# Row factor of the rms-norms applied at PSUM eviction, and one stream of weight units, in a two-block transformer kernel

## The chip, the cores and the metric

One core of a Trainium2 chip runs the whole program. The metric is the device time of one execution in microseconds; of several runs the median is given. Engines are named as the profile does: PE is TensorE, PEld its weight loads, DVE VectorE, ACT ScalarE, POOL GpSimd, SP the engine that issues the weight transfers.

## What is computed

256 tokens of width 1024 pass through two layers of a first block, a final rms-norm, and two layers of a second block. All products are fp32 in accuracy.

```python
def rms_norm(x, g):
    xf = x.astype(jnp.float32)
    y = xf * lax.rsqrt(jnp.mean(xf * xf, axis=-1, keepdims=True) + NORM_EPS)
    return (y * g.astype(jnp.float32)).astype(x.dtype)

def swiglu(x, w1, w2):
    gu = x @ w1
    g, u = gu[..., :D_FF], gu[..., D_FF:]
    return (jax.nn.silu(g) * u) @ w2
```

A layer of the first block is x + swiglu/2 (ffn0, hidden width 2816), then a hybrid mixer, then x + swiglu/2 (ffn1), each behind an rms-norm. The mixer multiplies the normed x by one wide matrix and feeds three branches: a gated linear recurrence (pa, with a 4-tap convolution and gates lr and li), latent attention with 8 heads (pb; queries and keys uq, uk, uv), and a convolution of 31 taps over 512 channels (pc) with a layer-norm. Three sigmoid gates weigh the branches' products (A, B, C), their sum goes through an output matrix (O). A layer of the second block is attention of several kinds over 24 heads (mixer2), whose output is normed before it is added to x, and a gated feed-forward with a causal 3-tap convolution of the hidden values (ffn2), normed the same way.

## The kernel before

Activations lie transposed: x is 8 tiles of 128 features x 256 tokens. To keep fp32 accuracy with fp32r matmuls each operand is split in a high and a low part, and a product is three matmuls of 128x128x256 (L570 to L576: w_hi by x_hi, w_hi by x_lo, w_lo by x_hi).

Weights come in units of 16 blocks of 128x128 (2048 columns; 1408 for half a down tile of a feed-forward, 1536 for most of mixer1's). For each unit SP issues a transfer into one of RAW_SLOTS=2 raw buffers (L535), ACT copies it rounded into w_hi (`split_hi`, L550), DVE subtracts that from the raw into w_lo (`split_lo`, L556), and PE waits for it. There are SPLIT_SLOTS=4 slots of w_hi and w_lo, and the code splits AHEAD=3 units ahead of the step it is at. The engines' instruction streams are in program order, with semaphores between them, so the place of a split in each engine's stream is fixed by hand: in the feed-forwards each step calls `split_next()`, in the mixers `split.until(unit)` (L565).

An rms-norm goes in this order: ACT squares each tile of x (L647), POOL adds the squares (L654), PE sums over the partitions with a matrix of ones (`norm_pe`, L607; in the second block `norm_pe_direct`, L616), ACT takes Ln and Exp(-0.5) (`norm_act_root`, L625, L627; a table load goes ahead), DVE multiplies x by gain and factor (L639), ACT makes h_hi of it (L633) and DVE h_lo. `first_products` (L578) then runs the high products of the next stage's first unit tile by tile.

ffn0, ffn1 (`ffn_pe` L661, `ffn_act` L701, `ffn_dve` L736): 22 up units, each filling one PSUM bank (gate half and value half) with 48 matmuls. Per unit ACT does silu from PSUM (L707), the next w_hi, and hid_hi (L710); DVE multiplies silu by the other half (L742), does the next w_lo, and hid_lo (L745). Eight down tiles of 66 matmuls follow, each two units, and DVE adds them to x (L759).

mixer1 (`mixer1_pe` L848, `mixer1_act` L945, `mixer1_dve` L1098) runs a list of steps: pa, pb, pc and the gates lr/li, latent norm, uq/uk/uv, then the 8 heads (S scores with the softmax helpers L800 to L837, T transposes, V values) interleaved with the 8 A tiles, then B, C and O. Its wide convolution is 31 taps for each of four channel tiles, spread over DVE's stream (`convolve`, L1110). For A, B and C both ACT (L1046 the gate's tanh, L1055 the split) and DVE (L1220 to L1244) do the tile first and split the next weights last. PE writes gate and branch product of one tile into the two halves of a bank. In C the order is gate, y_b, product (L1227), sum (L1233), m_hi (L1052), m_lo (L1242).

ffn2 (`ffn2_act` L1603, `ffn2_dve` L1654): per up unit ACT writes the last tap of both halves into silu and conv from PSUM (L1617, L1618), splits w_hi, makes hid_hi of the unit before (L1611), and does silu in place (L1624); DVE adds the two other taps of both halves (L1670), splits w_lo, makes hid_lo of the unit before (L1660) and multiplies (L1679):

```python
                last.then_inc(work.freed["v"].sem, 1)
                split_next()
                if j:
                    low_part(j - 1, more)
                dve.wait_ge(*silu2_ready(l, more + (j + 1)))
```

The norm behind mixer2 and ffn2 (`post_norm_dve`, L1585) scales the output before it is added to x. The engine programs (L1734 to L1893) loop over the layers of each block, so that each layer begins with its own squares and its own first splits.

## Time and profile before

| | us |
|---|---|
| median of 3 runs | 2339.92 |
| lowest and highest | 2333.58, 2339.92 |
| span of the profiled execution | 2346.1 |
| PE busy in it | 2101.0 |
| DVE busy | 1373.0 |
| ACT busy | 1154.1 |
| POOL busy | 89.1 |

The times come from executions without the profiler, the span from one with it. PE's busy time includes matmuls at half clock. Busy is no measure of what bounds a stage: the windows and time lines are. In a time line each row gives the start in us from the span's start, the length, the operation with its line, and in brackets how long the engine had been idle and what released it. Lengths of pipelined operations overlap a little, so start to start is the cost in a chain.

### The profile page before, as it was taken

To read this page: it belongs to the slowest core of one execution; us is meant where nothing else is said; L and a number is where in the kernel's file an instruction comes from. 1 tells how busy PE (TensorE), PEld (TensorE's weight loads), DVE (VectorE), ACT (ScalarE), POOL (GpSimd) and SP (SyncE) were. 2 spreads that over 40 slices of the span, in tenths; PEclk is the share of its full clock that TensorE was granted. 3 is DMA by queue.
4 is the path that set the end of the run, shared out by engine and by line. 5 is a ranking of instruction groups with operands and counts; after the bars stand their busy time and mean duration, and the time that the engine had idled before them with its cause. 6 is when DMAs were issued, how large, how long until landed. Compare 5 with 4: busy or idle time off the path is not lost.

```text
span 2346.1 us, 42047 instructions
## 1 busy us (share of the span) xinstructions
PE 2101.0 (90%) x15528; PEld 1971.9 (84%) x15528; DVE 1373.0 (59%) x2003; ACT 1154.1 (49%) x1793; POOL 89.1 (4%) x96
## 2 busy tenths in 40 slices
PE   5999978889998999977889996989899978898998
PEld 5999967879998999967879996855899968558998
DVE  5545698655545545698655535653587365536863
ACT  5444644454435445644544436445565354556653
POOL 5000000000000000000000000000100000000000
PEclk9999989899999999989989998975999989769999
DMA  5545333344454555323435444410354435003543
GB/s 177 186 164 188 141 99 109 123 174 165 177 184 159 179 171 179 135 95 108 146 138 197 157 147 149 173 45 1 125 181 164 136 137 190 19 19 129 182 165 116
DMA packets 53845, 330.03 MB, mean 141 GB/s; under 512 B 5969, under 2 KB 6481, under 8 KB 28497
## 3 DMA queue, kind: packets, MB, share of 16 engines
q1 hardware_dynamic: 53712, 328.34, 40.4%
q8 instruction: 74, 1.21, 0.2%
q14 instruction: 59, 0.48, 0.1%
HBM read 327.27 MB, written 1.05 MB: 140 GB/s over the span
## 4 chain that ended last, share of the span: by engine, by line
PE 66%; DVE 10%; ACT 9%; DVEq 7%; issue 5%; DMA 3%; ACTq 1%; SPq 0%
PE bank L574 19%; PE bank L576 18%; PE bank L575 18%; ACT w_hi L550 3%; DMA raw<-in_w 3%; DVE w_lo L556 2%; DVEq L1104 2%; DVE conv L1110 2%; PE bank L1378 1%; DVEq L805 1%; PE bank L1369 1%; PE bank L1365 1%; PE bank L1364 1%; DVEq L1232 1%; PE bank L585 1%
## 5 line engine op out<-in xcount | busy, mean ns | idle before, releaser
L556 DVE TENSOR_TENSOR w_lo<-raw,w_hi 128x2048 fp32r<-128x2048 f32 (+2 forms) x360 | 715.5, 1990 | 498.9 <-ACT w_hi L550 495.6
L574 PE MATMUL bank<-h_hi,w_hi 128*128 128x256 f32 x3008 | 865.1, 288 | 6.9 <-DVE w_lo L556 5.0
L575 PE MATMUL bank<-h_lo,w_hi 128*128 128x256 f32 x3008 | 858.0, 285 | 0.0
L576 PE MATMUL bank<-h_hi,w_lo 128*128 128x256 f32 x3008 | 857.4, 285 | 0.0
L550 ACT ACTIVATE w_hi<-raw 128x2048 fp32r<-128x2048 f32 (+2 forms) x360 | 599.9, 1668 | 245.7 <-DMA raw<-in_w 225.9
L574 PEld LDWEIGHTS bank<-h_hi,w_hi 128*128 128x128 f32 x3008 | 584.5, 194 | 9.7 <-DVE w_lo L556 5.7
L575 PEld LDWEIGHTS bank<-h_lo,w_hi 128*128 128x128 f32 x3008 | 584.5, 194 | 1.0
L576 PEld LDWEIGHTS bank<-h_hi,w_lo 128*128 128x128 f32 x3008 | 583.9, 194 | 0.0
L574 PE MATMUL bank<-hid_hi,w_hi 128*128 128x256 f32 x1056 | 298.0, 282 | 6.7 <-DVE conv L1670 6.7
L576 PE MATMUL bank<-hid_hi,w_lo 128*128 128x256 f32 x1056 | 298.4, 283 | 0.0
L575 PE MATMUL bank<-hid_lo,w_hi 128*128 128x256 f32 x1056 | 298.4, 283 | 0.0
L574 PEld LDWEIGHTS bank<-hid_hi,w_hi 128*128 128x128 f32 x1056 | 199.8, 189 | 7.1 <-issue 7.1
L576 PEld LDWEIGHTS bank<-hid_hi,w_lo 128*128 128x128 f32 x1056 | 199.7, 189 | 0.0
L575 PEld LDWEIGHTS bank<-hid_lo,w_hi 128*128 128x128 f32 x1056 | 199.5, 189 | 0.0
L707 ACT ACTIVATE silu<-bank 128x256 f32<-128x256 f32 x88 | 33.8, 384 | 273.1 <-PE bank L576 273.1
L1110 DVE SCALAR_TENSOR_TENSOR conv<-glu,vec,conv 128x256 f32<-128x256 f32 x240 | 107.0, 481 | 9.8
L742 DVE TENSOR_TENSOR hid<-silu,bank 128x256 f32<-128x256 f32 x88 | 37.0, 420 | 121.6 <-ACT silu L707 121.6
L647 ACT ACTIVATE sq<-x 128x256 f32<-128x256 f32 (+1 forms) x88 | 35.5, 416 | 140.1 <-DVE x L759 88.1
L812 ACT ACTIVATE probs<-probs,row 128x128 f32<-128x128 f32 x64 | 25.7, 401 | 143.2 <-DVE row L807 143.0
L585 PE MATMUL bank<-h_hi,w_hi 128*128 128x256 f32 x112 | 39.9, 373 | 43.7 <-ACT h_hi L633 43.7
L654 POOL TENSOR_TENSOR acc<-sq 128x256 f32<-128x256 f32 x11 | 8.1, 736 | 1813.8 <-ACT sq L647 1813.8
L1670 DVE SCALAR_TENSOR_TENSOR silu<-bank,vec,silu 128x255 f32<-128x255 f32 x88 | 42.4, 482 | 54.7 <-ACT conv L1618 48.4
(325 smaller groups left out, 2809.7 us busy)
## 6 DMA issues: line engine op xcount, KB each, us to landing
raw<-in_w SPq DMA_DIRECT2D x196, 1024.0 KB, 4.8
raw<-in_w SPq DMA_DIRECT2D x96, 704.0 KB, 4.1
raw<-in_w SPq DMA_DIRECT2D x52, 768.0 KB, 4.2
raw<-in_w SPq DMA_DIRECT2D x12, 512.0 KB, 3.5
raw<-in_w SPq DMA_DIRECT2D x4, 576.0 KB, 3.8
x<-in_x SPq DMA_DIRECT2D x1, 1024.0 KB, 4.9
out<-x SPq DMA_DIRECT2D x4, 256.0 KB, 2.3
const<-in_const SPq DMA_DIRECT2D x1, 548.0 KB, 3.5
```

The costliest lines, as they stand in the source:

```text
L550: act.activation(w_hi[:, s % SPLIT_SLOTS, 0:n], raw[:, s % RAW_SLOTS, 0:n], ACT.Copy).then_inc(st.hi_ready.sem, 1)
L556: dve.tensor_tensor(w_lo[:, s % SPLIT_SLOTS, 0:n], raw[:, s % RAW_SLOTS, 0:n], w_hi[:, s % SPLIT_SLOTS, 0:n].bitcast(F32), ALU.subtract).t ...
L574: pe.matmul(out, hi, x_hi, start=start, stop=False)
L575: pe.matmul(out, hi, x_lo, start=False, stop=False)
L576: return pe.matmul(out, lo, x_hi, start=False, stop=stop)
L585: pe.matmul(out, w_hi[:, s % SPLIT_SLOTS, at], h_hi[:, k], start=k == 0, stop=False)
L647: act.activation(sq[:, parity], src, ACT.Square).then_inc(nm.sq_ready.sem, 1)
L707: act.activation(silu[:, parity], bank[:, 0:T], ACT.Silu).then_inc(silu_ready.sem, 1)
L742: dve.tensor_tensor(hid[:, parity], silu[:, parity], bank[:, T:2 * T], ALU.mult).then_inc(work.freed["v"].sem, 1)
L1104: dve.drain()
L1110: last = dve.scalar_tensor_tensor(conv[:, t], glu[:, t, j:j + T], w, conv[:, t], ALU.mult, ALU.add)
L1670: last = dve.scalar_tensor_tensor(part, out[:, half * T:half * T + T - back], wcol(more + j, half, 2 - back), part, ALU.mult, ALU.add)
```

## The change

The diff has these parts.

1. The factor r of an rms-norm is no longer applied ahead of the products. As soon as a tile of x is final, ACT writes x times gain, rounded, into h_hi (`raw_high`) and DVE the rest into h_lo (`raw_low`). `first_products` now takes both first units of the next stage and both their halves: 64 high matmuls tile by tile, then (or, in the second block, after everything) the sum of squares, then 32 low ones. r goes to `rinv`, and DVE multiplies by it when it takes a bank out of PSUM: into `scaled` (128x512) in the feed-forwards, in place of ACT's reading of PSUM; for pa, pb, pc, the gate halves of A, B, C, and mixer2's f. Biases are added in further instructions. mixer2's values (va, vb) are scaled per token by ACT.
2. All weight units of all layers form one stream. The loops over layers are unrolled, splitting goes on over layer and block boundaries, and feed-forwards split FFN_AHEAD=4 units ahead. Before each root ahead of a feed-forward, `split.until(...)` asks for its first four units.
3. In mixer1 the split of the next weights stands ahead of A, B and C in ACT's and DVE's streams, and m_lo of a C tile is made in the step of the next. In ffn2 `low_part(j - 1)` of DVE stands ahead of the taps, `high_part(j - 1)` of ACT stays behind the split.
4. Tables of positions are computed on POOL, constants and vectors are loaded at other places of SP's stream, and the order of mixer2's steps changes a little.

```diff
+FFN_AHEAD = 4
...
-MIX2_ORDER = [("f", 0), ("f", 1), ("R", 0), ("f", 2), ("R", 1), ("f", 3), ("R", 2), ("f", 8), ("R", 3), ("va", 0),
+MIX2_ORDER = [("f", 0), ("f", 1), ("f", 2), ("R", 0), ("f", 3), ("R", 1), ("f", 8), ("R", 2), ("va", 0), ("R", 3),
...
+LAYER1_AT = [l * len(UNITS1) for l in range(DEPTH)]
+LAYER2_AT = [DEPTH * len(UNITS1) + l * len(UNITS2) for l in range(DEPTH)]
...
-        def first_products(pe, nm, l, m, outs):
...
+        def first_products(pe, nm, work, l, m, groups, stat):
+
+
+            outs = [(work.out(g)[:, half * T:half * T + T], s, half) for g, s in groups for half in range(2)]
             for k in range(KT):
                 pe.wait_ge(*nm.h_hi_ready(l, KT * m + k + 1))
-                for out, s, block in outs:
-                    at = slice((block + k) * P, (block + k + 1) * P)
-                    pe.matmul(out, w_hi[:, s % SPLIT_SLOTS, at], h_hi[:, k], start=k == 0, stop=False)
-                    pe.matmul(out, w_lo[:, s % SPLIT_SLOTS, at], h_hi[:, k], start=False, stop=False)
-            for k in range(KT):
-                pe.wait_ge(*nm.h_ready(l, KT * m + k + 1))
-                for out, s, block in outs:
-                    at = slice((block + k) * P, (block + k + 1) * P)
-                    pe.matmul(out, w_hi[:, s % SPLIT_SLOTS, at], h_lo[:, k], start=False, stop=k == KT - 1)
+                for out, s, half in outs:
+                    at = slice((half * KT + k) * P, (half * KT + k + 1) * P)
+                    pe.matmul(out, w_hi[:, s % SPLIT_SLOTS, at], h_hi[:, k], start=k == 0 and half == 0, stop=False,
+                              skip_group_check=half == 1)
+                    pe.matmul(out, w_lo[:, s % SPLIT_SLOTS, at], h_hi[:, k], start=False, stop=False, skip_group_check=half == 1)
+            stat()
+            for n, (out, s, half) in enumerate(outs):
+                for k in range(KT):
+                    if n == 0:
+                        pe.wait_ge(*nm.h_ready(l, KT * m + k + 1))
+                    at = slice((half * KT + k) * P, (half * KT + k + 1) * P)
+                    last = pe.matmul(out, w_hi[:, s % SPLIT_SLOTS, at], h_lo[:, k], start=False, stop=k == KT - 1,
+                                     skip_group_check=half == 1)
+                if half:
+                    last.then_inc(work.done_sem.sem, 1)
...
+            act.activation(into[:, 0:width], into[:, 0:width], ACT.Exp, scale=-0.5).then_inc(nm.std_ready.sem, 1)
...
+        def raw_high(act, nm, t, gain):
+
+            act.activation(h_hi[:, t], x[:, t], ACT.Identity, scale=gain).then_inc(nm.h_hi_ready.sem, 1)
+
+        def raw_low(dve, nm, l, m, t, gain):
+
+            dve.wait_ge(*nm.h_hi_ready(l, t + (KT * m + 1)))
+            dve.scalar_tensor_tensor(h_lo[:, t], x[:, t], gain, h_hi[:, t].bitcast(F32), ALU.mult,
+                                     ALU.subtract).then_inc(nm.h_ready.sem, 1)
...
+        def by_r(n):
+            return rinv[:, 0:T].unsqueeze(1).to_broadcast([P, n, T])
...
+        def ffn_act(act, l, w, at, then, split):
+            up, down, work = f"up{w}", f"down{w}", work1
 
             def gated(j, more, parity, split_next):
-                bank = banks[j % 4]
-                act.wait_ge(*work.done(l, (up, 0), more + j))
-                act.activation(silu[:, parity], bank[:, 0:T], ACT.Silu).then_inc(silu_ready.sem, 1)
+                act.wait_ge(*work.taken(l, (up, 0), more + j))
+                act.activation(scaled[:, parity, 0:T], scaled[:, parity, 0:T], ACT.Silu).then_inc(silu_ready.sem, 1)
                 split_next()
-                act.wait_ge(*work.taken(l, (up, 0), more + j))
+                act.wait_ge(*hid_made(l, more + (w * FT + j + 1)))
...
+                raw_high(act, n1, more + t, gain1(l2, n2_, more + t))
 
             with act.Fori(0, 3) as it:
                 for g in range(2):
...
-                    for e in range(2):
-                        split_hi(act, st, work, l, base + 2 * g + e, it * 4, it * 2)
+                    split_hi(act, base + 2 * g, it * 4, it * 2)
                     residual(g, it * 2)
+                    split_hi(act, base + 2 * g + 1, it * 4, it * 2)
...
+            def gated(j, more, parity, split_next, before=True):
                 bank = banks[j % 4]
+                dve.wait_ge(*work.done(l, (up, 0), more + j))
+                dve.tensor_tensor(halves(scaled[:, parity]), halves(bank[:, :]), by_r(2),
+                                  ALU.mult).then_inc(work.freed["v"].sem, 1)
+                if before:
+                    low_part(j - 1, more)
                 dve.wait_ge(*silu_ready(l, more + (w * FT + j + 1)))
-                dve.tensor_tensor(hid[:, parity], silu[:, parity], bank[:, T:2 * T], ALU.mult).then_inc(work.freed["v"].sem, 1)
+                dve.tensor_tensor(hid[:, parity], scaled[:, parity, 0:T], scaled[:, parity, T:2 * T],
+                                  ALU.mult).then_inc(hid_made.sem, 1)
                 split_next()
...
         def mixer1_act(act, l, split):
-            st, work = first, work1
+            work, at1 = work1, LAYER1_AT[l] + MIX1_AT
             for kind, i in EVAC1:
                 g = (kind, i)
                 out = work.out(g)
-                late = kind in ("lr", "li", "A", "B", "C")
-                if g in UNIT_OF and not late:
-                    split.until(UNIT_OF[g] + AHEAD)
+                if g in UNIT_OF and kind not in ("lr", "li"):
+                    split.until(at1 + UNIT_OF[g] + AHEAD)
...
+                    act.wait_ge(*gate_scaled(l, n + 1))
+                    last = act.activation(gate[:, i % 2], gate[:, i % 2], ACT.Tanh, scale=0.5,
                                           bias=derived[:, BRANCH_VEC[kind] + i:BRANCH_VEC[kind] + i + 1])
                     if kind == "C":
+                        act.wait_ge(*merge_step(l, n - 1))
                         act.activation(y_b[:, i % 2], out[:, T:2 * T], ACT.Identity,
                                        bias=col("b_pw", i)).then_inc(work.freed_sem(g), 1)
                         act.wait_ge(*merge_step(l, n + 1))
                         act.activation(m_hi[:, i], merged[:, i], ACT.Copy).then_inc(m_hi_ready.sem, 1)
                     else:
                         last.then_inc(gate_ready.sem, 1)
-                    split.until(UNIT_OF[g] + AHEAD)
...
+            def low_merged(i):
+                dve.wait_ge(*m_hi_ready(l, i + 1))
+                dve.tensor_tensor(m_lo[:, i], merged[:, i], m_hi[:, i].bitcast(F32), ALU.subtract).then_inc(m_split.sem, 1)
...
-                if g in UNIT_OF and kind not in ("A", "B", "C"):
-                    split.until(UNIT_OF[g] + AHEAD)
+                if g in UNIT_OF:
+                    split.until(at1 + UNIT_OF[g] + AHEAD)
...
+                    dve.tensor_tensor(pad_r[:, i, LRU_TAPS - 1:], out[:, 0:T], rinv[:, 0:T], ALU.mult)
+                    dve.tensor_tensor(gelu[:, i], out[:, T:2 * T], rinv[:, 0:T], ALU.mult).then_inc(work.freed_sem(g), 1)
+                    dve.drain()
...
                 elif kind in ("A", "B", "C"):
+                    dve.wait_ge(*work.done(l, g))
+                    dve.tensor_tensor(gate[:, i % 2], out[:, 0:T], rinv[:, 0:T], ALU.mult).then_inc(gate_scaled.sem, 1)
                     if kind == "A":
                         convolve(TAPS_AT[kind])
                         dve.wait_ge(*gate_ready(l, i + 1))
                         dve.scalar_tensor_tensor(merged[:, i], gate[:, i % 2], 1.0, out[:, T:2 * T], ALU.add,
                                                  ALU.mult).then_inc(work.freed_sem(g), 1)
                         dve.drain().then_inc(merge_step.sem, 1)
-                        split.until(UNIT_OF[g] + AHEAD)
                         continue
                     if kind == "C":
+                        if i:
+                            low_merged(i - 1)
...
                     if kind == "B":
-                        split.until(UNIT_OF[g] + AHEAD)
                         convolve(TAPS_AT[kind] if i < MU_AFTER - 1 else 4 * CONV_TAPS)
                         if i == KT - 1:
                             dve.wait_ge(*cv_hi_ready(l, 1))
                             dve.tensor_tensor(cv_lo[:], conv[:], cv_hi[:].bitcast(F32), ALU.subtract).then_inc(cv_split.sem, 1)
-                    if kind == "C":
-                        dve.wait_ge(*m_hi_ready(l, i + 1))
-                        dve.tensor_tensor(m_lo[:, i], merged[:, i], m_hi[:, i].bitcast(F32),
-                                          ALU.subtract).then_inc(m_split.sem, 1)
-                        split.until(UNIT_OF[g] + AHEAD)
+                    if g == ("C", KT - 1):
...
+        def raw_of_new(act, l, m):
 
             for t in range(KT):
-                act.wait_ge(*x_new(l, n // 2 * KT + t + 1))
-                square(act, n2, l, KT * n + t + 1, x[:, t], t % 2)
+                act.wait_ge(*x_new(l, m * KT + t + 1))
+                raw_high(act, n2, t, gain2(l, m, t))
+                square(act, n2, l, KT * 2 * m + t + 1, x[:, t], t % 2)
...
+                act.wait_ge(*work.taken(l, (up, 0), more + j))
+                act.activation(silu[:, parity], scaled[:, parity, 0:T], ACT.Identity, scale=wcol(more + j, 0, 2), bias=bcol(more + j, 0))
+                act.activation(conv2[:, parity], scaled[:, parity, T:2 * T], ACT.Identity, scale=wcol(more + j, 1, 2),
                                bias=bcol(more + j, 1)).then_inc(last_tap_ready.sem, 1)
                 split_next()
                 if j:
                     high_part(j - 1, more)
-                act.wait_ge(*work.taken(l, (up, 0), more + j))
+                act.wait_ge(*taps_ready(l, more + (j + 1)))
                 act.activation(silu[:, parity], silu[:, parity], ACT.Silu).then_inc(silu2_ready.sem, 1)
...
+                dve.wait_ge(*(work.done(l, (up, j)) if j < 2 else work.done(l, (up, 2), more + (j - 2))))
+                dve.tensor_tensor(halves(scaled[:, parity]), halves(out[:, :]), by_r(2), ALU.mult).then_inc(work.freed["v"].sem, 1)
+                if j:
+                    low_part(j - 1, more)
                 dve.wait_ge(*last_tap_ready(l, more + (j + 1)))
                 for back in (1, 2):
                     for half, into in enumerate((silu, conv2)):
                         part = into[:, parity, back:T]
-                        last = dve.scalar_tensor_tensor(part, out[:, half * T:half * T + T - back], wcol(more + j, half, 2 - back),
-                                                        part, ALU.mult, ALU.add)
+                        last = dve.scalar_tensor_tensor(part, scaled[:, parity, half * T:half * T + T - back],
+                                                        wcol(more + j, half, 2 - back), part, ALU.mult, ALU.add)
                     if back == 1:
                         dve.drain()
-                last.then_inc(work.freed["v"].sem, 1)
+                last.then_inc(taps_ready.sem, 1)
                 split_next()
-                if j:
-                    low_part(j - 1, more)
                 dve.wait_ge(*silu2_ready(l, more + (j + 1)))
...
+                split.until(at + FFN_AHEAD - 1)
+                norm_act_root(act, work1, n1, l, 0, rinv)
...
+                split.until(LAYER2_AT[l] + FFN2_AT + FFN_AHEAD - 1)
+                norm_act_root(act, work2, n2, l, 1, std)
+                raw_of_new(act, l, 1)
+                norm_act_root(act, work2, n2, l, 2, rinv)
```

## Rows read from the trace of the kernel before

**Rows 1.** The page's busy times over the span, by engine.

```profile
PE 2101.0 (90%) x15528; PEld 1971.9 (84%) x15528; DVE 1373.0 (59%) x2003; ACT 1154.1 (49%) x1793; POOL 89.1 (4%) x96
```

**Rows 2.** Windows: length, busy (x count) of PE, PEld, DVE, ACT, POOL; clock, DMA.

```profile
30.00:217.00 187.00, 186.70 (x1556) 186.15 (x1556) 98.20 (x94) 81.00 (x91) 16.60 (x15) 1.00 0.54 185
218.00:230.70 12.70, 9.51 (x55) 8.21 (x54) 9.50 (x21) 9.39 (x14) 0.00 (x0) 0.87 0.23 85
329.00:395.00 66.00, 51.54 (x372) 47.82 (x371) 59.87 (x128) 33.20 (x77) 0.00 (x0) 0.89 0.28 90
511.40:527.70 16.30, 9.29 (x54) 8.11 (x54) 8.72 (x19) 9.28 (x15) 0.73 (x1) 0.79 0.36 130
711.30:729.60 18.30, 9.41 (x55) 8.35 (x54) 11.82 (x20) 13.87 (x17) 0.00 (x0) 0.72 0.17 60
1406.90:1442.60 35.70, 21.41 (x117) 17.45 (x117) 17.85 (x31) 22.32 (x32) 0.00 (x0) 0.81 0.44 156
1662.70:1684.30 21.60, 13.72 (x71) 10.24 (x71) 13.60 (x26) 13.89 (x26) 0.69 (x1) 0.84 0.26 99
```

**Rows 3.** PE's time line, first products: start, length, operation, [idle before <-releaser].

```profile
25.44 0.58 PE L585 MATMUL bank<-h_hi,w_hi 128*128 128x256 f32 x1 [11.06 <-ACT h_hi L633]
25.82 0.42 PE L586 MATMUL bank<-h_hi,w_lo 128*128 128x256 f32 x1
...
26.46 0.41 PE L585 MATMUL bank<-h_hi,w_hi 128*128 128x256 f32 x1
```

**Rows 4.** Groups by form on DVE: busy us, mean ns, then idle time before.

```profile
L556 DVE TENSOR_TENSOR w_lo<-raw,w_hi 128x1408 fp32r<-128x1408 f32 x96 | 156.0, 1625 | 170.9 <-ACT w_hi L550 170.9
...
L1494 DVE TENSOR_TENSOR sq<-bank,sin 128x512 f32<-128x512 f32 x10 | 6.9, 692 | 8.0 <-PE bank L1315 7.0 <-issue 1.0
```

**Rows 5.** DVE's time line in an up step of ffn2, layer 0.

```profile
1743.34 0.48 DVE L1670 SCALAR_TENSOR_TENSOR silu<-bank,vec,silu 128x255 f32<-128x255 f32 x1 [0.97 <-ACT conv L1618]
...
1745.17 2.28 DVE L556 TENSOR_TENSOR w_lo<-raw,w_hi 128x2048 fp32r<-128x2048 f32 x1
1747.37 0.42 DVE L1660 TENSOR_TENSOR hid_lo<-hid,hid_hi 128x256 f32 x1
1747.71 0.42 DVE L1679 TENSOR_TENSOR hid<-silu,conv 128x256 f32<-128x256 f32 x1
```

**Rows 6.** ACT's time line in the same step.

```profile
1742.18 0.57 ACT L1617 ACTIVATE silu<-bank,vec 128x256 f32<-128x256 f32 x1 [2.23 <-PE bank L576]
...
1743.09 1.91 ACT L550 ACTIVATE w_hi<-raw 128x2048 fp32r<-128x2048 f32 x1
1744.90 0.41 ACT L1611 ACTIVATE hid_hi<-hid 128x256 f32 x1
```

**Rows 7.** ACT's time line at both ends of ffn2, layer 0.

```profile
1669.06 0.72 ACT L647 ACTIVATE sq<-x 128x256 f32<-128x256 f32 x2 [2.21 <-DVE x L1593]
...
1872.43 0.39 ACT L647 ACTIVATE sq<-bank 128x256 f32<-128x256 f32 x1 [7.17 <-PE bank L576]
```

**Rows 8.** DVE's time line in mixer1's A stage, layer 0.

```profile
337.68 0.17 DVE L826 RECIPROCAL row<-row 128x2 f32<-128x2 f32 x1
337.94 3.35 DVE L1110 SCALAR_TENSOR_TENSOR conv<-glu,vec,conv 128x256 f32<-128x256 f32 x7
...
341.83 1.76 DVE L556 TENSOR_TENSOR w_lo<-raw,w_hi 128x1536 fp32r<-128x1536 f32 x1 [0.21 <-issue]
```

**Rows 9.** ACT's time line in the same step.

```profile
338.94 1.48 ACT L550 ACTIVATE w_hi<-raw 128x1536 fp32r<-128x1536 f32 x1
```

**Rows 10.** DVE's time line in mixer1's C stage, layer 0.

```profile
463.80 0.42 DVE L1233 TENSOR_TENSOR scr<-scr,sq 128x256 f32<-128x256 f32 x1
...
466.09 1.76 DVE L556 TENSOR_TENSOR w_lo<-raw,w_hi 128x1536 fp32r<-128x1536 f32 x1 [0.95 <-ACT w_hi L550]
...
468.26 0.42 DVE L1233 TENSOR_TENSOR scr<-scr,sq 128x256 f32<-128x256 f32 x1
```

**Rows 11.** ACT's time line in the same stage.

```profile
466.52 0.48 ACT L1046 ACTIVATE gate<-bank,derived 128x256 f32<-128x256 f32 x1 [0.46 <-PE bank L576]
```

More of the change, by code:

```diff
@@ L608, in norm_pe @@
             pe.wait_ge(*nm.sq_ready(l, KT * n + KT))
[L609 to L618 removed]
+            last = pe.matmul(bank[:, 0:T], ones, last_sq, start=False, stop=True)
```

596 lines of the change are left out of this document (304 added, 292 removed).

## Prediction

> **What bounds the kernel now.** I read the page's busy times first: TensorE (PE) is busy for nine tenths of the span [rows 1], so the first question is where it is not. Next the table by windows. Inside a feed-forward phase PE never rests: one matmul per 0.120 us (187.00 us for 1556 matmuls) at full clock [rows 2], so an up unit of 48 matmuls takes 5.77 us and a down tile of 66 takes 7.9 us. At each rms-norm the same table shows the loss: a window's length less 0.120 us for each of its matmuls. That gives 6.1 us at ffn0 to mixer1 (two of these, one for each layer, as of all but one of the next), 9.8 at mixer1 to ffn1 (two), 11.7 at the end of layer 0 (one), 21.7 at an entry of mixer2 (two), and 13.1 at the post-norm ahead of ffn2 (two) [rows 2]. These are what the change can win. Then the time lines of VectorE (DVE) and ScalarE (ACT) inside the stages whose order the change rewrites, to see how long one unit's chain is beside PE's work for it: that is what it can lose.
>
> **Gains at the norms.** Today r is needed before the first product; after, the products start on x times gain, and only the eviction needs r. The trace shows a start at 25.44 us [rows 3]. Without squares, root and split ahead of them I put it at about 19.4 (x, the constants and two weight units must still arrive), and both first units run together: -6.7. Mixer1 to ffn1: squares, root and eight splits leave the path; about half a microsecond remains of each window's loss, for the last tile's own split: -9.2 and, for the second, which is a little longer, -9.9. End of layer 0: -11.6. Entries of mixer2: about 8 of the 21.7 us stay (the final norm or the post-norm itself, since x must be finished first; then f evictions that wait for r while PE runs out of banks): -13.2 and -13.1. Together -63.7. At ffn0 to mixer1 I book nothing: PE starts 6 us earlier, but pa's eviction is now DVE work (one eviction of a whole bank is 0.69 us [rows 4], a bias pass and two drains follow) and the GELU behind it holds ACT before the next weight split, so the early start is given back within the stage. It reappears as a later lr/li chain, +3.3 in layer 0 and +1.6 in layer 1.
>
> **Adding work to DVE costs little by itself.** The 132 new evictions of up units (22 in each of six feed-forward phases) at 0.69 us are hidden where a step has slack. In ffn0/ffn1 the new circle is eviction 0.69, SiLU 0.38, w_hi 1.9, w_lo 2.3, about 5.4 us against PE's 5.77: it just fits, cost nothing; if it doesn't, 0.3 us for each of 88 units, 26 us, which goes into the range.
>
> **ffn2's up phase: the wait that closes a circle.** Before, DVE does for unit j: four taps, w_lo, then hid_lo(j-1), then hid(j) [rows 5]. ACT does conv and silu, w_hi, then hid_hi(j-1) [rows 6]. ACT's 1.9 us of w_hi run beside DVE's taps, and a step takes PE's 5.77. After, DVE takes hid_lo(j-1) ahead of the taps, while ACT leaves hid_hi(j-1) behind w_hi. So DVE's queue (taps, w_lo, hid and the next eviction) stands behind a wait for ACT's split, and ACT's next step stands behind DVE's next eviction. Nothing overlaps. Start to start from rows 5 and 6: eviction 0.69, silu and conv 0.91, w_hi 1.81, hid_hi 0.41, hid_lo 0.34, taps 1.83, w_lo 2.20, hid 0.34, and about 0.1 for semaphores: 8.6 us. For the last four steps the split is a down unit's (1408 columns, 1.6 us for 2.3 on DVE [rows 4], and about as much less on ACT): 7.4. Eighteen of one and four of the other are 184.4 us; 15 of the 16 half down tiles follow, 59.4. When does the circle start? Today x_new's first tile is squared at 1669.06, and the last down tile of the phase at 1872.43 [rows 7]. The change puts the third and fourth ffn2 weight unit ahead of this root; one more w_hi of 1.91 us and a wait for its transfer, since only two raw slots exist: +5 (between 2, the split alone, and 8). From 1674.1 come 6.8 us of eight tiles, 32 low products (3.8), the sum over partitions (1) and the root with its table load (2.3): r is there at about 1687.7. The end is then 1687.7 + 184.4 + 59.4 = 1931.5, where today it is about 1872.3: +59.2 a layer, +118.4 for two. The 13.1 us of the boundary are already inside this (units 0 and 1 end 10 us earlier, the fourth split takes 5 back).
>
> **Mixer1's A stage.** Today DVE runs seven convolution taps (3.35 us) while ACT does the softmax scaling, the gate and w_hi; w_lo starts 0.21 us after DVE is free [rows 8, 9]. After, w_lo stands ahead of the taps. It waits for ACT, whose w_hi starts at 338.94 today and 0.36 earlier without the gate ahead of it, and takes 1.48: DVE, done with the reciprocal at 337.85, is idle for about 2.3 us with the hand-over, then the gate's own eviction 0.42. Each period grows by 2.72. Six periods count in full and the two at the edges 3.3 together: +19.6 a layer. PE's lead can't hide it: in this stretch PE is already idle for 14.5 of 66.00 us [rows 2], so the chain of heads sets the pace. Bounds: 0 if the score chain of the next head runs meanwhile, 22 if all eight count.
>
> **Mixer1's C stage.** Today a tanh and y_b are done while DVE ends the w_lo before, and a unit takes 4.46 us (463.80 to 468.26 [rows 10]). After, one line: w_hi 1.40, w_lo 1.68, gate 0.42, tanh and y_b 0.84, product 0.45, sum 0.45 [rows 10, 11], m_hi's 0.42 and drains: 5.8 us, 6.7 where the unit split is one of 2048 columns. Less the banks of lead it is +9.3 a layer (bounds 5 and 14). In B the same front-loaded split is mostly hidden by taps: +2.5 with the layer-norm chain. pb and pc evictions go to DVE before ACT can bias them: the latent root comes 2.7 later, four pc units 0.95 in all: +3.8 (3.65 rounded up). Mixer1 inside: 3.8 + 19.6 + 2.5 + 9.3 = 35.2; two layers 70.4, with the anchors 75.3.
>
> **Mixer2 inside, code and queues.** f's evictions move from ACT to DVE at about the same length; SP's order changes only by small transfers behind weights; the unrolled layers need more instruction fetch, of which the trace before shows no stall. I book 0, between -4 and +10.
>
> **The sum** against the profiled execution (its span is 2346.1, its run and the median 2339.9 stand 0.3% apart): -63.7 + 75.3 + 118.4 = +130.0. On the median that is 2470.
>
> **TensorE's clock.** In ffn2's new steps PE works 5.77 us of 8.6. The stage nearest to that is A, with 51.54 of 66.00 us busy: granted clock 0.89, so mostly 2.4 GHz [rows 2]. I keep full clock. The Trainium skill, TensorE: Matmul & The Clock Gate, Part 1 (The HAM clock gate) says the gate passes either half or all pulses, by how busy the engine has lately been, and its part on oscillation tells of kernels that fall back in each wait. By that rule matmuls would cost the double. The price by rows: after an idle stretch matmuls follow each other in about 0.213 us (25.82 to 26.46 is three [rows 3]), 10.2 us a unit, 1.6 above the circle.
>
> **Rivals.** (1) *The boundaries win and the circles hide* (faster). One mechanism: PE's lead of four banks and four split slots. It decides if a step's circle is under 5.77 us, which asks that ACT do w_hi(j+4) before eviction j. For it: DVE is busy for 59% and ACT for 49% of the span only [rows 1]. Against it: ACT's queue is in order and w_hi stands behind conv(j). Price: the gains, -63.7, and ffn2's -5.5 twice: about 2265. (2) *ffn2's circle is open*, since hid_hi(j-1) is done by the time: then DVE's own work sets the step, 6.25 us, +10.6 a layer less 5.5: 11.6 + 10.2 = +21.8, 2362 (slower by 0.9%). (3) *The clock falls in ffn2*: 22 units at 1.6 us, twice: +70, 2540. (4) *The boundaries don't open*, the change doing less than it says because DVE and ACT reach raw_high/raw_low late: the 63.7 and the 11 stay: about 2545. (5) *Mixer1 hides its splits*, the A and C terms near their lower bounds: 130 - 48 = +82, 2422; this is inside the main case's range.
>
> **How the numbers follow.** Main case with (5): 0.80, of which most lies in 2412 to 2520 (mixer1 -48/+15, ffn0/1 up to +26, start of the circle ±6, mixer2 +10). (1) 0.07, (2) 0.05, (3) 0.05, (4) 0.03. The range 2412 to 2520 leaves out about 2 in 10. A measurement can tell 0.3% (7 us) from no change. Faster takes (1): 0.07; same 0.01 (the foot of (2)); slower 0.92.
>
> **What would show it.** In the profile after: ffn2's up phase at 8.5 us a unit with DVE's largest idle time at hid_lo released by ACT hid_hi; w_lo rows in A ending an idle time on ACT w_hi; DVE idle in C the same way; windows at the norms 6 to 12 us shorter. The prediction is wrong if ffn2's steps still take 5.8 us, or if PE's clock in them reads about 0.5, or if PE still waits 9 us at mixer1 to ffn1.

## The result, and the profile after

| | before | after |
|---|---|---|
| median of the runs, us | 2336.75 (4 runs, 2331.93 to 2339.92) | 2531.16 (4 runs, 2519.41 to 2534.84) |
| span of the profiled execution, us | 2346.1 | 2517.5 |

The change makes the kernel slower: the ratio is 1.0806, with a 95% interval of 1.0764 to 1.0849. The profiled execution of after is the fastest of its four runs, and the span of before's lies 9 us above the median of before, so the two spans differ by 171 us where the medians differ by 194.

The page's busy times after the change and the shares of the chain that ended last, by engine:

```profile
PE 2110.5 (84%) x15496; PEld 1993.7 (79%) x15496; DVE 1501.3 (60%) x2166; ACT 1150.4 (46%) x1770; POOL 122.8 (5%) x135
```

```profile
PE 45%; DVE 22%; ACT 16%; issue 6%; DVEq 5%; DMA 4%; ACTq 1%; POOLq 0%; SPq 0%
```

Against [rows 1] PE has the same work and is busy for 84% of the span, no longer 90%. DVE has 128 us more to do, but it is still idle for 40% of the span, so its load alone does not say where 171 us went. The chain says more. PE has 45% of it, and DVE and ACT 38% together; in the kernel before, PE had 66% of this line and they had 19%. So other engines now set the pace for long stretches.

Which stretches, a comparison by stage shows. The times are the ends of DVE's last operation of a stage, read from its time lines; the column "moved" is how much later, or earlier, the stage's end lies in the profiled execution after, less the same for the stage ahead.

| stage, up to | before | after | moved | predicted |
|---|---|---|---|---|
| layer 0 ffn0, last residual | 218.8 | 215.1 | -3.6 | -6.7 |
| layer 0 mixer1, last O tile | 516.5 | 561.7 | +48.7 | +38.5 |
| layer 0 ffn1, last residual | 711.9 | 755.4 | -1.6 | -9.2 |
| layer 1 ffn0 | 913.8 | 948.8 | -8.5 | -11.6 |
| layer 1 mixer1 | 1211.5 | 1292.0 | +45.5 | +36.8 |
| layer 1 ffn1 | 1407.5 | 1486.0 | -2.0 | -9.9 |
| layer 0 mixer2, first tile of x | 1668.9 | 1729.8 | -17.7 | -8.2 |
| layer 0 ffn2, first tile of x | 1877.7 | 2001.3 | +62.8 | +54.2 |
| layer 1 mixer2 | 2130.4 | 2243.6 | -10.4 | -8.1 |
| layer 1 ffn2 | 2339.8 | 2510.7 | +57.7 | +54.2 |
| sum | | | +170.9 | +130.0 |

(In the last column the 5 us for the third and fourth weight unit ahead of the post-norm's root are put into the row of mixer2, where they fall.)

**ffn2, the largest term.** DVE's time line in an up step of ffn2, layer 0, after:

```profile
1801.74 0.43 DVE L1723 TENSOR_TENSOR hid_lo<-hid,hid_hi 128x256 f32 x1 [3.56 <-ACT hid_hi L1673]
1802.08 0.48 DVE L1737 SCALAR_TENSOR_TENSOR hid<-scaled,vec,hid 128x255 f32<-128x255 f32 x1
...
1803.92 2.28 DVE L568 TENSOR_TENSOR w_lo<-raw,w_hi 128x2048 fp32r<-128x2048 f32 x1
1806.12 0.41 DVE L1744 TENSOR_TENSOR hid<-hid,conv 128x256 f32<-128x256 f32 x1
1806.46 0.68 DVE L1730 TENSOR_TENSOR scaled<-bank,rinv 128x512 f32<-128x512 f32 x1
1810.67 0.43 DVE L1723 TENSOR_TENSOR hid_lo<-hid,hid_hi 128x256 f32 x1 [3.54 <-ACT hid_hi L1673]
```

and ACT's in the same step:

```profile
1804.03 0.42 ACT L1686 ACTIVATE hid<-hid 128x256 f32<-128x256 f32 x1 [2.47 <-DVE conv L1737]
1807.31 0.60 ACT L1679 ACTIVATE hid<-scaled,vec 128x256 f32<-128x256 f32 x1 [2.86 <-DVE scaled L1730]
...
1808.32 1.90 ACT L562 ACTIVATE w_hi<-raw 128x2048 fp32r<-128x2048 f32 x1
1810.12 0.40 ACT L1673 ACTIVATE hid_hi<-hid 128x256 f32 x1
```

A step takes 8.93 us (1801.74 to 1810.67), against 5.78 in [rows 5]'s stretch (taps 1743.34, next taps 5.78 later in the same time line). Follow it round: hid_lo 0.34, taps 1.84, w_lo 2.20, hid 0.34, eviction and hand-over 0.85 (1806.46 to 1807.31), silu and conv 1.01, w_hi 1.80, hid_hi and hand-over 0.55. No two of these overlap: while ACT splits, DVE stands in the 3.54 us of idle time ahead of hid_lo, and while DVE works, ACT stands in its 2.47 and 2.86, with one operation between them (the silu in place, 0.42, beside w_lo). This is the circle that was forecast, 0.3 us longer.

**Mixer1's A stage**, DVE's time line after:

```profile
355.54 0.17 DVE L868 RECIPROCAL row<-row 128x2 f32<-128x2 f32 x1
357.95 1.76 DVE L568 TENSOR_TENSOR w_lo<-raw,w_hi 128x1536 fp32r<-128x1536 f32 x1 [2.24 <-ACT w_hi L562]
359.62 0.42 DVE L1274 TENSOR_TENSOR gate<-bank,rinv 128x256 f32<-128x256 f32 x1
359.96 3.34 DVE L1140 SCALAR_TENSOR_TENSOR conv<-glu,vec,conv 128x256 f32<-128x256 f32 x7
...
366.16 0.17 DVE L868 RECIPROCAL row<-row 128x2 f32<-128x2 f32 x1
```

The seven taps stood ahead of w_lo in [rows 8] and covered ACT's w_hi. Now they stand behind it, DVE idles 2.24 us ahead of w_lo, and a period is 10.62 us. The like period before is 7.93 us, so this is the 2.7 that were forecast; the 8.13 of [rows 8]'s first period is one of the longer ones.

**Mixer1 to ffn1.** What PE waited for from 556 to 580 us, after (waiting line, releaser: us in total, times, longest):

```profile
PE bank L601 <- DVEq L1315: 6.5, 1, 6.5
```

L601 is the first high product of ffn1, and L1315 is where DVE sets free the bank of the last O tile. Nothing of x is what PE waits for here.

**The clock.** Windows of the kernel after (columns as in [rows 2]): the A stage, and ffn2's up phase.

```profile
336.00:425.00 89.00, 59.53 (x379) 54.18 (x378) 66.73 (x141) 35.70 (x78) 0.00 (x0) 0.79 0.24 80
1780.00:1900.00 120.00, 93.00 (x658) 90.36 (x657) 68.30 (x105) 50.25 (x69) 0.00 (x0) 0.89 0.34 120
```

In ffn2's up phase the granted clock is 0.89, so mostly 2.4 GHz, although PE is idle for 27 of 120 us.

### The profile page after: what moved, and what is told of

It reads as the page before. It is cut to its first block, busy times and chain, and to the rows that moved or that the text cites. A ratio compares the mean times of both kernels' runs of the same rounds, so it can differ in the third digit from the quotient of the medians.

```text
span 2517.5 us, 39985 instructions
## 1 busy us (share of the span) xinstructions
PE 2110.5 (84%) x15496; PEld 1993.7 (79%) x15496; DVE 1501.3 (60%) x2166; ACT 1150.4 (46%) x1770; POOL 122.8 (5%) x135
## 4 chain that ended last, share of the span: by engine, by line
PE 45%; DVE 22%; ACT 16%; issue 6%; DVEq 5%; DMA 4%; ACTq 1%; POOLq 0%; SPq 0%
PE bank L589 12%; PE bank L590 12%; PE bank L591 11%; DVE w_lo L568 9%; ACT w_hi L562 8%; DMA raw<-in_w 4%; DVE conv L1140 2%; PE bank L601 2%; PE bank L603 2%; DVEq L1134 2%; PE bank L610 1%; PE bank L1437 1%; DVE scaled L1730 1%; DVE hid L1737 1%; PE bank L1428 1%
## 5 line engine op out<-in xcount | busy, mean ns | idle before, releaser
L590 PE MATMUL bank<-h_lo,w_hi 128*128 128x256 f32 x2800 | 811.1, 290 | 0.0
L591 PE MATMUL bank<-h_hi,w_lo 128*128 128x256 f32 x2800 | 809.5, 289 | 0.0
L589 PEld LDWEIGHTS bank<-h_hi,w_hi 128*128 128x128 f32 x2800 | 558.0, 199 | 92.4 <-DVE w_lo L568 78.2
L590 PEld LDWEIGHTS bank<-h_lo,w_hi 128*128 128x128 f32 x2800 | 558.1, 199 | 1.3
L591 PEld LDWEIGHTS bank<-h_hi,w_lo 128*128 128x128 f32 x2800 | 556.9, 199 | 0.0
L731 ACT ACTIVATE scaled<-scaled 128x256 f32<-128x256 f32 x88 | 36.8, 418 | 263.7 <-DVE scaled L767 263.7
L601 PE MATMUL bank<-h_hi,w_hi 128*128 128x256 f32 x320 | 90.0, 314 | 69.1 <-ACT h_hi L655 33.2
L601 PEld LDWEIGHTS bank<-h_hi,w_hi 128*128 128x128 f32 x320 | 70.8, 221 | 71.5 <-issue 55.2
L1723 DVE TENSOR_TENSOR hid_lo<-hid,hid_hi 128x256 f32 (+1 forms) x44 | 18.7, 426 | 142.9 <-ACT hid_hi L1673 142.9
L767 DVE TENSOR_TENSOR scaled<-bank,rinv 128x512 f32<-128x512 f32 x88 | 60.6, 689 | 66.0 <-PE bank L591 41.2
```

The lines of the kernel that those rows point to most:

```text
L589: pe.matmul(out, hi, x_hi, start=start, stop=False)
L590: pe.matmul(out, hi, x_lo, start=False, stop=False)
L591: return pe.matmul(out, lo, x_hi, start=False, stop=stop)
L601: pe.matmul(out, w_hi[:, s % SPLIT_SLOTS, at], h_hi[:, k], start=k == 0 and half == 0, stop=False, skip_group_check=half == 1)
L731: act.activation(scaled[:, parity, 0:T], scaled[:, parity, 0:T], ACT.Silu).then_inc(silu_ready.sem, 1)
L767: dve.tensor_tensor(halves(scaled[:, parity]), halves(bank[:, :]), by_r(2), ALU.mult).then_inc(work.freed["v"].sem, 1)
```

## The experiments

Times are medians, and "less" without a kernel's name means less than the changed kernel's 2531.16. That was not measured again; the kernel before, 2336.75 when it was, ran beside the experiments at 2338.35 (e1 to e4), 2342.18 (e5 to e8) and 2342.87 (e9 to e11), so a difference from 2531.16 is certain to some 6 us only. Steps are means over 14 steps of an up phase in layer 0's ffn2.

### Is ffn2's step a circle, and what closes it?

e1_low_late. In the changed kernel's `ffn2_dve`:

```diff
-                if j:
-                    low_part(j - 1, more)
                 dve.wait_ge(*last_tap_ready(l, more + (j + 1)))
...
                 last.then_inc(taps_ready.sem, 1)
                 split_next()
+                if j:
+                    low_part(j - 1, more)
```

> The changed kernel with one edit: in ffn2 DVE makes hid_lo of the unit before behind its weight split again. Circle theory: the changed kernel's step of 8.94 us is one serial line; with the edit ACT's w_hi runs beside DVE's taps, the line is eviction 0.85, silu and conv 1.01, taps 1.84, w_lo 2.20, hid_lo 0.34, hid 0.34, 6.6 us. 2.3 us less for each of 21 units, twice: about 97 us less than the changed kernel, some 2435. Clock theory (TensorE at half clock in these phases sets the pace): the step stays near 8.9 us and the time near 2531. Eviction theory (DVE's added 0.69 us of work alone is what costs): the step stays over 8 us.

Measured: 2450.76, 80 us less than the changed kernel; the step is 6.81 us for 8.94.

e2_high_first. In the changed kernel's `ffn2_act`:

```diff
                 parity = j % 2
+                if j:
+                    high_part(j - 1, more)
                 act.wait_ge(*work.taken(l, (up, 0), more + j))
...
                 split_next()
-                if j:
-                    high_part(j - 1, more)
```

> The changed kernel with one edit on the other side: in ffn2 ACT makes hid_hi of the unit before first in its step, ahead of the weight split. Circle theory: hid_lo then lies in the gap in which DVE waits for conv; the line is 0.85, 1.01, 1.84, 2.20, 0.34 and hand-overs, 6.3 us; about 108 us less than the changed kernel, some 2423, and a little less than with hid_lo behind the split. Clock theory: no change, near 2531.

Measured: 2428.58, 103 us less; the step is 6.49 us. DVE's time line there:

```profile
1800.17 0.68 DVE L1730 TENSOR_TENSOR scaled<-bank,rinv 128x512 f32<-128x512 f32 x1
1800.96 0.43 DVE L1723 TENSOR_TENSOR hid_lo<-hid,hid_hi 128x256 f32 x1
1802.28 0.48 DVE L1737 SCALAR_TENSOR_TENSOR hid<-scaled,vec,hid 128x255 f32<-128x255 f32 x1 [0.89 <-ACT conv L1682]
```

The 3.54 us of idle time ahead of hid_lo are gone; 0.89 remain while ACT does silu and conv. One line moved on either engine opens the circle, with no work taken away, so it is the order. The load of the eviction, still 0.69 us a step, is not it. Nor is the clock: PE, at 0.89 in the changed kernel's window, waits there for w_lo in each step.

e3_before_low_first. In the kernel before, DVE's `low_part(j - 1, more)` is moved ahead of the taps, as in the change.

> The kernel before with one edit: in ffn2 DVE makes hid_lo of the unit before ahead of the taps, as the changed kernel does, while ACT still reads PSUM itself. If the place of hid_lo alone closes the circle, each step takes some 8 us and the time rises by about 100 us. If it takes both, the early hid_lo and DVE's eviction ahead of ACT's step, then ACT's own line sets the step: silu and conv 0.91, w_hi 1.81, hid_hi 0.41, hid_lo 0.35, taps 1.84, silu 0.42 and hand-overs, 6.05 us for PE's 5.77, about 12 us more, 2350. I expect the second.

Measured: 2348.54, ratio 1.0049 (1.0022 to 1.0075), and 6.04 us a step. The forecast was 6.05 and 2350. So the early hid_lo alone costs 0.3 us a step, not 3. The circle closes because ACT's silu and conv, which read PSUM as soon as PE was done, now also wait for DVE's eviction, and that stands behind the whole step of DVE before.

### Mixer1: the place of the split, or the gate's eviction?

e4_late_splits. In `mixer1_act` and `mixer1_dve`:

```diff
-                if g in UNIT_OF and kind not in ("lr", "li"):
+                if g in UNIT_OF and kind not in ("lr", "li", "A", "B", "C"):
                     split.until(at1 + UNIT_OF[g] + AHEAD)
...
                         last.then_inc(gate_ready.sem, 1)
+                    split.until(at1 + UNIT_OF[g] + AHEAD)
...
                         dve.drain().then_inc(merge_step.sem, 1)
+                        split.until(at1 + UNIT_OF[g] + AHEAD)
                         continue
```

> The changed kernel with the weight splits of mixer1's A, B and C steps behind the step's own work again, on ACT and on DVE. Order theory: the 16 us that the A stage gained, most of C's 9 and of B's 7 go back, 25 to 32 us a layer, 50 to 64 in all: about 2475. Rival, the gate's eviction by DVE is what costs: then only a few us return, 2520 to 2531.

Measured: 2504.87, 26 us less, half of what was expected. By stage, layer 0 (before, after, e4): from the first to the last A tile 54.7, 71.1, 56.7 us, with another 4 won ahead of the first; B 44.0, 51.1, 48.9; C 34.5, 43.6, 42.6. In A the order was the cause. In B and C it hardly was, and at the three passages to the next stage 2 to 3 us each were lost again.

e7_late_and_early_gate adds, for B and C, the scaling of the next gate ahead of the split, and in C puts m_lo back into its own step:

```diff
+                    step = EVAC1[EVAC1.index(g) + 1]
+                    if step[0] == kind:
+                        scale_gate(step)
+                        early.add(step)
+                    if kind == "C":
+                        low_merged(i)
                     split.until(at1 + UNIT_OF[g] + AHEAD)
```

> The edit of e4, and in the B and C stages DVE scales the next step's gate ahead of its weight split, with m_lo in its own step again. What e4 left lost in B and C (B 48.9 us for 44.0 before, C 42.6 for 34.5) should be DVE's eviction in series with tanh and y_b behind w_lo: then about 12 us a layer come back against e4, 2480. If it is DVE's added work itself, or the clock, little changes: about 2500.

Measured: 2477.57, 27 us less than e4; C 34.6 us, B 46.1. A step of C, DVE's time line:

```profile
480.41 1.76 DVE L568 TENSOR_TENSOR w_lo<-raw,w_hi 128x1536 fp32r<-128x1536 f32 x1 [0.34 <-ACT w_hi L562]
482.08 0.42 DVE L1292 SCALAR_TENSOR_TENSOR sq<-gate,y_b 128x256 f32<-128x256 f32 x1
...
483.55 0.42 DVE L1162 TENSOR_TENSOR gate<-bank,rinv 128x256 f32<-128x256 f32 x1 [0.55 <-PE bank L591]
483.89 0.42 DVE L1152 TENSOR_TENSOR m_lo<-scr,m_hi 128x256 fp32r<-128x256 f32 x1
484.86 1.76 DVE L568 TENSOR_TENSOR w_lo<-raw,w_hi 128x1536 fp32r<-128x1536 f32 x1 [0.56 <-ACT w_hi L562]
```

The step is 4.45 us, that of [rows 10] again, and the gate's eviction now even waits 0.55 us for PE. ACT does tanh and y_b beside DVE's w_lo once more. Two things moved in this run, but m_lo is not the cause: in e4 it ran inside DVE's wait for tanh and y_b, with 0.61 us of that wait left behind it. In C the same work costs 9 us in one order and nothing in the other (in layer 1, 9.8 and 1.6). In B 2 of the 7 us remain in layer 0 and 4 of 8 in layer 1, not explained here.

### The boundaries

e5_two_banks. In `ffn_pe`:

```diff
-            work.wait_banks_free(pe, l, [(up, j) for j in range(4)])
+            work.wait_banks_free(pe, l, [(up, j) for j in range(2)])
...
             if late_stat:
                 norm_pe(pe, work, nm, l, n)
+            work.wait_banks_free(pe, l, [(up, j) for j in range(2, 4)])
```

> The changed kernel with one edit: ffn_pe waits for the first two banks ahead of the first products and for the other two behind them, not for all four ahead. Bank theory: at mixer1 to ffn1 PE stood still for 6.5 us until the last O tile was evicted; the high products of seven tiles now go into that gap and about 6 us a layer come back, 0.5 more at the other norms: about 13 us less than the changed kernel, 2518. Rival, the last tile of x rules the end of this stage anyway: no change, 2531.

Measured: 2508.32, 23 us less than the changed kernel, nearly twice the forecast. From the last O tile to the first hid of ffn1: 15.1 us before (15.7 in layer 1), 13.9 after, 7.4 here, in each layer; at the end of layer 0 (last residual to first hid) 19.2, 14.0, 9.9. What PE waited for from 550 to 580 us:

```profile
PE bank L601 <- issue: 1.0, 1, 1.0
```

The wait for the last O tile's bank had eaten the gain at this norm. The three intervals (6.5 twice and 4.1) make 17 of the 23 us; I can't place the other 6, and the spans of the two profiled executions differ by 8.5 only.

e6_third_fourth_late. In both engine programs `split.until(... + FFN_AHEAD - 1)` ahead of the post-norm's root becomes `split.until(... + 1)`, and the rest follows x's tiles:

> The changed kernel with one edit: the third and fourth ffn2 weight unit are split behind the post-norm's root and x's tiles, on ACT and DVE, instead of ahead of the root. In the changed kernel ACT waited 2.9 us for the transfer and split 1.9 us ahead of the root. If these 5 us are on the path: 10 us less in all, 2521. If they only take the place of a later wait: 2531.

Measured: 2517.84, 13 us less. ACT's time line at layer 0's post-norm, first the changed kernel:

```profile
1719.85 0.36 ACT L666 ACTIVATE sq<-bank 128x256 f32<-128x256 f32 x1
...
1723.49 1.91 ACT L562 ACTIVATE w_hi<-raw 128x2048 fp32r<-128x2048 f32 x1 [2.91 <-DMA raw<-in_w]
1725.42 1.28 ACT L641 ACT_TABLE_LOAD   x1
...
1729.83 0.51 ACT L655 ACTIVATE h_hi<-x,const 128x256 fp32r<-128x256 f32 x1 [2.13 <-DVE x L1655]
```

then e6:

```profile
1730.08 0.36 ACT L666 ACTIVATE sq<-bank 128x256 f32<-128x256 f32 x1
...
1730.83 1.28 ACT L641 ACT_TABLE_LOAD   x1
...
1735.23 0.51 ACT L655 ACTIVATE h_hi<-x,const 128x256 fp32r<-128x256 f32 x1 [2.12 <-DVE x L1655]
```

From the last square to x's first tile it was 9.98 us and is 5.15: 4.8 us a layer, for which 5 had been booked. The ends of the stages don't show it, as mixer2 itself took another time in the two executions (below); the local reading does.

### All mends together

e8_mended has e2, e5, e6 and e7, and in `ffn2_dve` the next bank is evicted ahead of the split:

```diff
                 last.then_inc(taps_ready.sem, 1)
+                if j:
+                    low_part(j - 1, more)
+                if not is_last:
+                    evict(j + 1, more)
                 split_next()
```

> All mends together: hid_hi first on ACT, and DVE evicts ffn2's next bank ahead of its weight split (the step should fall from 6.49 us to PE's 5.8: 30 us in all); late splits and early gates in mixer1; two banks; the third and fourth unit late. By sum from the changed kernel: -103, -30, -52, -13, -10: about 2323, 0.6% faster than the kernel before. If the boundary gains don't exist at all it stays above 2337.

Measured: 2366.24, ratio to before 1.0088 (1.0063 to 1.0114), and 7.07 us a step in ffn2, worse than e2's 6.49. I had left hid_hi of the unit before at the head of ACT's step. There it waits for the last operation of DVE's step and holds up silu and conv, whose input is ready 2.5 us earlier:

```profile
1757.08 0.42 ACT L1685 ACTIVATE hid_hi<-hid 128x256 f32 x1 [3.15 <-DVE hid L1761]
1757.41 0.59 ACT L1693 ACTIVATE hid<-scaled,vec 128x256 f32<-128x256 f32 x1
```

e9_mended_again moves it between conv and the split:

```diff
+                if j:
+                    high_part(j - 1, more)
                 split_next()
-                if j:
-                    high_part(j - 1, more)
                 act.wait_ge(*taps_ready(l, more + (j + 1)))
```

(shown against the changed kernel).

> e8 with one edit: in ffn2 ACT makes hid_hi of the unit before between conv and the weight split, not first. In e8 the step took 7.08 us, because hid_hi, which waits for DVE's last operation, stood ahead of silu and conv, whose input had long been there. If that is the whole of it the line falls to DVE's own 5.4 us of work, PE's 5.77 sets the step, and 1.3 us times 21 units, twice, come back: 50 us less than e8's 2366, about 2314, 1% faster than the kernel before. If DVE's load or the clock sets the step, it stays near 6.5 or more and the time near 2345.

Measured: 2305.27, ratio to before 0.983 (0.9793 to 0.9867). DVE's time line in ffn2:

```profile
1740.73 0.47 DVE L1750 SCALAR_TENSOR_TENSOR hid<-scaled,vec,hid 128x255 f32<-128x255 f32 x1
...
1743.26 0.69 DVE L1740 TENSOR_TENSOR scaled<-bank,rinv 128x512 f32<-128x512 f32 x1 [0.28 <-PE bank L591]
1743.87 2.28 DVE L568 TENSOR_TENSOR w_lo<-raw,w_hi 128x2048 fp32r<-128x2048 f32 x1
1746.07 0.42 DVE L1761 TENSOR_TENSOR hid<-hid,conv 128x256 f32<-128x256 f32 x1
1746.40 0.48 DVE L1750 SCALAR_TENSOR_TENSOR hid<-scaled,vec,hid 128x255 f32<-128x255 f32 x1
```

and the window of its up phase:

```profile
1698.00:1776.00 78.00, 78.00 (x652) 78.00 (x652) 73.54 (x116) 51.39 (x72) 0.00 (x0) 1.00 0.53 184
```

DVE is busy for 73.54 of 78 us with all the evictions, and PE never rests. So the change as a whole (row factor at the eviction and one stream of weight units; no run takes them apart) is worth 1.7%, 38 us, in an order that lets the engines overlap, and costs 8% in its own order.

e10_mended_pc is e9 with mixer1's first convolution tap in another form of instruction and four taps put ahead of the wait for the sigmoid in two pc tiles.

```diff
-                            last = dve.tensor_scalar(conv[:, t], glu[:, t, 0:T], w, col("dw_b", t), ALU.mult, ALU.add)
+                            last = dve.scalar_tensor_tensor(conv[:, t], glu[:, t, 0:T], w, col("dw_b", t).to_broadcast([P, T]), ALU.mult, ALU.add)
```

> e9 and two edits in mixer1's pc stage: the first tap of the wide convolution as a scalar_tensor_tensor with a broadcast bias in place of tensor_scalar, and four taps put between pc's evictions and the wait for the sigmoid (tiles 2 and 3). The two first taps took 5.01 us beside POOL's one 4.56 us operation. If tensor_scalar and POOL's operation hinder each other and scalar_tensor_tensor doesn't, 4 us a layer come back, and about 1 of the two waits of 0.57: 10 us less than e9. If any DVE operation is held up by POOL's, nothing changes but the 2 us.

Measured: 2306.29, ratio to before 0.9842 (0.9803 to 0.9881), no difference from e9, though DVE's two waits of 0.57 us at those pc tiles are gone.

e11_before_first_tap has this line in the kernel before.

> The kernel before with only the first tap of the wide convolution as a scalar_tensor_tensor. If it is this form that POOL's operation holds up: the two taps take 0.9 us in place of 5.02, 4 us a layer, 2332. If not: 2339.

Measured: 2343.38 against 2342.87, ratio 1.0001 (0.9976 to 1.0025). The form makes no difference that can be measured; the last section has the row.

## Why the prediction was wrong

The sign and the largest mechanism were right. The size was not: +130 us were forecast, +194 measured, and 2531 lies outside 2412 to 2520. Against the profiled execution's +171 the sum is 41 us short; the other 23 are the spread of the runs, 14 of them after's profiled execution lying under its median and 9 before's lying above. The step whose mechanism failed is the boundary at mixer1 to ffn1, 15 of the 41 us; B and pc, 18 more, were mis-sized, and ffn2 is 12 over. Some 12 that mixer2 seemed to win hide part of it, most of them by luck with the clock. By steps:

- **ffn2's circle: right, under-sized by 0.3 us a step.** The sum of the durations was 8.6, the step 8.94. The hand-overs were mis-sized: 0.1 for all of them, where the time line has 0.16 from eviction to silu, 0.14 from hid_hi to hid_lo, and 0.10 more in silu and conv. Not all of it reaches the phase: the first step is shorter (evictions at 1746.39 and 1753.15) and the last three take 7.37, as forecast, so from the first eviction to the last down tile it is 246.3 and 246.1 us for 243.8, some 2.4 a layer. From x's first tile to r 13.6 us were forecast (1674.1 to 1687.7) and 16.6 measured in layer 0 (1729.83, and DVE's first eviction at 1746.39), 15.8 in layer 1. In layer 0 PE had idled for 9.52 us, and its first 24 products follow each other in 0.213 us and not 0.120, at a granted clock of 0.50:

```profile
1730.40:1735.60 5.20, 5.12 (x24) 5.15 (x25) 4.91 (x7) 4.19 (x12) 3.26 (x4) 0.50 0.30 124
```

  These cost 2.2 of the 3 us, since PE works without a gap from there on: the 64 high products alone take 7.7 us even at 0.120, where the sum had the 6.8 of x's eight tiles. And one term was missing: at the end of ffn2 in layer 0, ahead of the last root, ACT now waits for a weight transfer and splits it,

```profile
1994.90 1.91 ACT L562 ACTIVATE w_hi<-raw 128x2048 fp32r<-128x2048 f32 x1 [1.44 <-DMA raw<-in_w]
```

  so that from the last square to x's first tile it is 8.6 us for 5.2 before; in layer 1, which no units follow, it is 5.2 as before. e1, e2 and e3 show the circle's mechanism from three sides.
- **The boundary at mixer1 to ffn1: the step that failed.** "Squares, root and eight splits leave the path; about half a microsecond remains" gave -9.2 and -9.9. It was -1.6 and -2.0. The sum asked when x's tiles are ready and not what else stands ahead of the first product: ffn_pe waits for all four banks. That line is the same in the kernel before, where the norm hid it. e5 shows it: 6.5 us at either mixer1 to ffn1 and 4 at the end of layer 0. This is 15 of the 41 us. The end of layer 0 (-8.5 for -11.6) and the start (-3.6 for -6.7) are short by 3 each. For the first e5 names the cause. At the start PE's first product is at 20.25, released by DVE's w_lo, where 19.4 was forecast and 25.44 stood before; of these 5.2 us 3.6 are left at the end of the stage, and why I haven't tested.
- **A: right.** +2.72 was forecast for a period and 2.69 measured (10.62 for 7.93). 19.6 us a layer were booked; 16.4 came between the first and last A tile and 4.3 ahead of the first. e4 gives 18.7 of these 20.7 back by order alone.
- **C: the size right (9.3 forecast, 9.2 and 9.8 measured), the reason half right.** The line of 5.8 us was there. But I had put it down to the early split. e4 gives back 1 us, e7 the rest: it is the gate's eviction by DVE, which puts tanh and y_b in series.
- **B and pc: mis-sized.** B was booked at 2.5 and took 7.1 and 8.0, by the same series of eviction and tanh, which I had only counted in C (e7 gives back 2.8 and 1.6 us of it, so the rest is argued). The four pc units were booked at 0.95 together; each costs 1.3 (two evictions of 0.34, and 0.57 in which DVE waits for the sigmoid), 5.2 a layer. These two are 18 of the 41 us.
- **mixer2: better than forecast** by 9.5 and 2.3 us; the 5 us ahead of the root were there (e6). In layer 0 the surplus is luck: the profiled execution before had a granted clock of 0.77 in this stage and the one after 0.82. e11, which has the old order here, took 9 us less than before at 0.82 (last section), and against it the gain is 13.4 us where 13.2 were forecast.
- **The rivals.** (3), the clock falling in ffn2, gave 2540, the number nearest to the result, and is wrong all the same: the clock there was 0.89, and the step equals the sum of DVE's and ACT's operations and hand-overs. The rule of the Trainium skill, TensorE: Matmul & The Clock Gate, Part 1 (The HAM clock gate), that the gate passes half or all pulses by how busy the engine has lately been, doesn't speak against this: 93.00 of 120.00 us busy kept it mostly at all pulses here. What the idle time does cost is small: from 0.89 in this window to 1.00 in e9's, and PE is not what the step waits for. (1), the circles hidden and the boundaries won, was forecast at 2265 and given 0.07. It needs an order the change doesn't have. e9, which has it, reaches 2305. (4), the boundaries not opening, was half true, at one norm of two, for a reason it didn't name.

## What to carry to other kernels

When an operation moves from one in-order engine to another, draw one step of both as a circle with every wait in it, and compare its length with the bound: here 0.69 us of extra work cost 3.2 us a step, because the engine that used to start on its own now stood behind the other's whole step. The cure is order, not less work: take a bank out ahead of the long independent operation (the weight split), and put what waits for the other engine's last result behind what is ready. And when a wait is removed, list every other wait ahead of the same instruction; the next one (four banks for two) may have been hidden by it.

## What the runs showed of the hardware

- A POOL operation and a DVE operation can shut each other out, and in the rows here the one that starts first runs at its usual length. POOL's one TENSOR_TENSOR of 32x2048 starts 0.01 to 0.02 us ahead of DVE's first tap in every kernel, and that tap then takes 4.7 to 4.9 us and ends behind it; elsewhere a pair of first taps takes 0.74 (tensor_scalar) or 0.88 (scalar_tensor_tensor). DVE and POOL in e11, with the tap as scalar_tensor_tensor:

```profile
298.66 5.23 DVE L1108 SCALAR_TENSOR_TENSOR conv<-glu,vec 128x256 f32<-128x256 f32 x2
```

```profile
298.65 4.56 POOL L1266 TENSOR_TENSOR k<-a_t 32x2048 f32<-32x2048 f32 x1 [83.14 <-DVE a_t L1188]
```

  With tensor_scalar it is 5.02 us, so the form of DVE's instruction makes no difference between these two. The other way round, in the kernel before, DVE's split starts first and keeps its 2.29 us, and POOL's add of 128x256, 0.74 us elsewhere, takes 2.50:

```profile
1660.52 2.29 DVE L556 TENSOR_TENSOR w_lo<-raw,w_hi 128x2048 fp32r<-128x2048 f32 x1 [3.47 <-ACT w_hi L550]
```

```profile
1660.90 2.50 POOL L658 TENSOR_TENSOR acc<-acc,sq 128x256 f32<-128x256 f32 x1 [1.44 <-ACT sq L647]
```

  The first costs 4.3 us of DVE's time a layer in both kernels. Whether the kernel's time would fall by it, and what the two engines share, no run shows.

- The time of mixer2 goes with the granted clock, and that differs between executions with the same work. The stage in layer 0, from the last residual of ffn1 to the last square, in before and in e11, which have the same order here, then in the changed kernel and in e6, whose code here is the same:

```profile
1407.50:1663.80 256.30, 220.24 (x1148) 171.01 (x1148) 123.20 (x234) 132.64 (x285) 6.20 (x6) 0.77 0.27 97
```

```profile
1407.80:1655.10 247.30, 208.78 (x1148) 163.61 (x1148) 123.25 (x234) 132.65 (x286) 6.21 (x6) 0.82 0.29 100
```

```profile
1486.00:1719.90 233.90, 202.30 (x1144) 161.18 (x1144) 122.38 (x234) 122.22 (x274) 11.38 (x12) 0.82 0.25 89
```

```profile
1488.20:1730.10 241.90, 217.41 (x1144) 168.92 (x1144) 122.17 (x235) 121.75 (x274) 11.37 (x12) 0.76 0.24 85
```

  The number of matmuls and the busy times of DVE and ACT agree within each pair; the time differs by 8 to 9 us. A difference of 5 us in a later stage can therefore only be read inside that stage, as with e6.
